# Summing 32 modulation tiles on VectorE instead of TensorE, in an 8-core block kernel

### What does this kernel compute?

```python
mod_x = (silu(c) @ ada_w + ada_b).reshape(-1, 6, D_MODEL)     # 1024 -> 6 * 1024
hx = rmsnorm(x, norm1_g) * (1 + mod_x[:, 1]) + mod_x[:, 0]
px = hx @ w_in
y_x = merge(px, mlstm_out(h_lat, ...) , shortconv(...)) @ w_o
x = x + mod_x[:, 2] * y_x
hx = rmsnorm(x, norm2_g) * (1 + mod_x[:, 4]) + mod_x[:, 3]
x = x + mod_x[:, 5] * conv_ffn(hx, w_up, ff_conv_w, ff_conv_b, w_down)
out = rmsnorm(x, final_g)
```

### What was edited?

The 24 late and 8 gate5 tiles leave the sequence of TensorE's weight tiles. They are loaded into two raw buffers of their own, `SUM_BUFS`: one new buffer, and one taken from the four, so that from the heads to the merge gates the other weights have three. VectorE multiplies each tile by the conditioning and adds up the eight row blocks; one matmul per tile with a column of ones then sums the 128 partitions. `LOADED_BEHIND` says behind which loads the tiles are loaded, `SUMMED_AT`, `SUMMED_EARLY` and `SUMMED_LATE` at which items VectorE sums them. The gate5 vector is spread over rows by a matmul of ones with a diagonal that VectorE makes. To make room, some temporaries share memory with others.

```diff
+SUMS = H * LATE + KT
+SLOTS = 6
+PER_PAIR = 2 * SUMS // H
+SUM_BUFS = (RAW - 1, RAW)
+SUMMED_AT = {("v", 6): (0,), ("v", 7): (1,), ("v", 8): (2,), ("v", 9): (3,)}
+SUMMED_EARLY = {("k", 0, 1): (4,), ("k", 0, 0): (6 - PER_PAIR, 7 - PER_PAIR)}
+SUMMED_LATE = {("k", 0, 1): (5,)}
+LOADED_BEHIND = {("q", 1): (0, 1), ("q", 0): (2 - PER_PAIR, 3 - PER_PAIR), ("o", 0): (4 - PER_PAIR, 5 - PER_PAIR),
+                 ("v", 0): (6 - PER_PAIR, 7 - PER_PAIR)}
...
-        order += [("late", 0), ("q", 0), ("o", 0), ("late", 1)]
+        order += [("q", 0), ("o", 0)]
         if g % 2 == 0:
             order += [("v", part) for part in range(PARTS["v"])]
-        items += [(kind, g, part) for kind, part in order + [("late", 2)]]
+        items += [(kind, g, part) for kind, part in order]
...
+            b = w % (RAW - 1) if 0 <= w < TILE["mgm", KT - 1] - TILE["k", 0] else n % RAW
+            table[n] = take(n, b, b)
+        for q in LOAD_SUMS.get(n, ()):
+            table[N_W + q] = take(N_W + q, SUM_BUFS[q % 2], SUM_BUFS[q % 2])
...
 # TensorE, late_columns
-                modulation_columns(("late_cols", g), mrow, 0, 2 * LATE)
+                pe.wait_ge(summed, g * GROUP)
+                for i in range(GROUP):
+                    ins = mm(ps[:, e % RING, i:i + 1], sums[:, ((g - 1) * GROUP + i) % SLOTS, :], ones[:, 0:1],
+                             start=True, stop=True)
+                ins.then_inc(full, 1)
...
 # TensorE, gate_row
-                    ins = mm(ps[:, B_T + half, :], select5[:, :], mrow5[:, half * 512:(half + 1) * 512],
+                    ins = mm(ps[:, B_T + half, :], ones[:, :], gate5_diag[:, 4 * half:4 * half + 4, :],
...
 # VectorE
+            def sum_tile(i):
+
+                w = raw(N_W + i)
+                dve.wait_ge(*loaded(N_W + i))
+                chain.step(vec.tensor_tensor(w, w, cs[:, :, 0:1].broadcast_to([P, KT, P]), ALU.mult))
+                chain.step(vec.tensor_tensor(w[:, 0:4], w[:, 0:4], w[:, 4:8], ALU.add))
+                chain.step(vec.tensor_tensor(w[:, 0:2], w[:, 0:2], w[:, 2:4], ALU.add))
+                if i >= SLOTS:
+                    dve.wait_ge(full, ENTRY["late_cols", (i - SLOTS) // GROUP + 1] + 1)
+                vec.tensor_tensor(sums[:, i % SLOTS, :], w[:, 0], w[:, 1], ALU.add).then_inc(summed, 1)
...
+                sum_tiles(g, SUMMED_EARLY.get((kind, part, g % 2), ()))
                 if kind == "v" and part == NCH - 1:
                     lo_split(n + 1 + AHEAD)
                     weighted_values(g)
+                if kind == "v":
+                    sum_tiles(g, SUMMED_AT.get((kind, part), ()))
...
+                sum_tiles(g, SUMMED_LATE.get((kind, part, g % 2), ()))
...
 # the queue of the loads
-                elif n >= RAW and i < RAW:
-                    sp.wait_ge(*lo_done(n - RAW))
+                if n == N_W + SUM_BUFS.index(RAW):
+                    sp.wait_ge(row_turned, 1)
+                if BEFORE[n] is not None:
+                    sp.wait_ge(*taken(BEFORE[n]))
```

More of the change, by code:

```diff
@@ L107, with sums_of @@
 ODD = {("k", 0): ("outer -1",), ("k", 1): ("out0 -1", "out1 -1", "norm -1"), ("q", 0): ("turn_h -1",)}
[L110 to L114, removed]
 COLS_AT = 1
 TAIL = {2: ("turn",), 3: ("outer",), 4: ("out0", "out1"), 5: ("norm",), 6: ("turn_h",)}
+def sums_of(g, which):
+    return [i for i in (PER_PAIR * (g // 2) + q for q in which) if 0 <= i < SUMS]
 def steps_behind(kind, g, part):
@@ L155, in plan @@
     for kind, g, part in HEAD_ITEMS:
-        if part == 0 or kind == "late":
-            add((kind, g, part) if kind == "late" else (kind, g), TILES.get(kind, 1), PARTS.get(kind, 1))
+        if part == 0:
+            add((kind, g), TILES.get(kind, 1), PARTS.get(kind, 1))
             assert kind != "v" or tile["v", g] % WS < WS - 1
@@ L164, in plan @@
         add(("wm", j))
-    for item in WO_ITEMS:
-        add(item)
+    for j in range(KT):
+        add(("wo", j))
     add(("a", 0))
@@ L174, in plan @@
     add(("d", FT - 1), entries=0)
+    weights = len(last)
+    for i in range(SUMS):
+        tile[("late", i // LATE, i % LATE) if i < H * LATE else ("gate5", i - H * LATE)] = weights + i
     return tile, entry, last
@@ L202, with buffers, take @@
 TILE, ENTRY, LAST = plan()
-N_ALL = len(LAST)
+N_W = len(LAST)
+N_ALL = N_W + SUMS
 DOWN = {TILE["d", f]: f for f in range(FT)}
-SHARED = [n for n in range(N_ALL) if LAST[n] is None]
-BEFORE_CONV = [TILE["late", g, 1] for g in range(H)]
+SHARED = [n for n in range(N_W) if LAST[n] is None]
+LOAD_SUMS = {TILE[kind, g]: sums_of(g, which) for (kind, odd), which in LOADED_BEHIND.items() for g in range(odd, H, 2)}
+LOAD_SUMS.update({TILE["mgm", q]: sums_of(H, LOADED_BEHIND[kind, 0]) for q, kind in ((1, "q"), (2, "o"), (3, "v"))})
+def buffers():
+    buf, before, count, user = [], {}, [], {}
+    loads = [0] * (RAW + 1 + FRAW)
+    def take(n, b, sem):
+        before[n], user[b] = user.get(b), n
+        loads[sem] += 1
+        return b, sem, loads[sem]
+    table = {}
+    for n in range(N_W):
+        i, w = n - TILE["a", 0], n - TILE["k", 0]
+        if i >= 0:
+            b = i % FRAW if i % FRAW < RAW else RAW + 1 + i % FRAW - RAW
+            table[n] = take(n, b, RAW + 1 + i % FRAW)
+        else:
+            b = w % (RAW - 1) if 0 <= w < TILE["mgm", KT - 1] - TILE["k", 0] else n % RAW
+            table[n] = take(n, b, b)
+        for q in LOAD_SUMS.get(n, ()):
+            table[N_W + q] = take(N_W + q, SUM_BUFS[q % 2], SUM_BUFS[q % 2])
+    return table, before
+BUFFER, BEFORE = buffers()
 def by_pool(n):
@@ L219, in by_pool @@
     return n == TILE["c", 0] or n > TILE["b", 0] and n % 2 == 0
-LO_POOL = [by_pool(n) for n in range(N_ALL)]
-LO_COUNT = [sum(q == LO_POOL[n] for q in LO_POOL[:n + 1]) for n in range(N_ALL)]
+LO_POOL = [by_pool(n) for n in range(N_W)]
+LO_COUNT = [sum(q == LO_POOL[n] for q in LO_POOL[:n + 1]) for n in range(N_W)]
 def need(eng, sem, count):
@@ L275, in layer @@
         cs = keep_t("cs", [P, KT, 2])
-        cs_pair = keep_t("cs_pair", [P, KT, 4], F32R)
         add_pair = keep_t("add_pair", [4, 2])
-        mrow = keep_t("mrow", [4, 2 * LATE * P])
+        sums = keep_t("sums", [P, SLOTS, P])
         cond_sb = keep_t("cond_sb", [P, KT, 2])
-        mod = keep_t("mod", [P, 5 * KT, 2])
+        mod = keep_t("mod", [P, 2 * KT, 2])
+        mod_late = keep_t("mod_late", [P, SUMS])
         gain = keep_t("gain", [P, 3, KT])
@@ L311, in layer @@
             *short, ("x_in", [P, NL, D], F32), ("junk_x", [P, D], F32), ("stat", [P, 3, NCH], F32))
-        (_, g_i, g_f, g_e, g_b, g_s, g_keep, g_one, gbias, w_keep, w_lf, w_i, w_b, w_m, w_a, w_em, mb) = scoped(
+        (_, g_i, g_f, g_e, g_b, g_s, g_keep, g_one, gbias, w_m, w_a, w_em, mb) = scoped(
             ("below_rows", [P, size_short], F32),
             *[(f"g_{n}", [64, TA], F32) for n in ("i", "f", "e", "b", "s", "keep", "one")], ("gbias", [64, 2], F32),
-            *[(f"w_{n}", [64, WIN], F32) for n in ("keep", "lf", "i", "b", "m", "a", "em")], ("mb", [64, 2], F32))
-        (a_raw, og, h_tok, h_tmp, tiny, k_raw, kc_raw, k_t, q_raw, q_c, q_t, k_tok, v_tok, vw, wgt, qs, m_bc, a_bc,
+            *[(f"w_{n}", [64, WIN], F32) for n in ("m", "a", "em")], ("mb", [64, 2], F32))
+        w_keep, w_lf, w_i, w_b = [w_raw[0:64, RAW, 2 * q:2 * q + 2, :].rearrange("p k n -> p (k n)") for q in range(4)]
+        (a_raw, og, h_tok, tiny, k_raw, kc_raw, k_t, q_raw, q_c, q_t, k_tok, v_tok, vw, wgt, qs, m_bc, a_bc,
          state) = scoped(
             ("a_raw", [P, KT, WIN], F32), ("og", [P, 2, WIN], F32), ("h_tok", [P, NB, P], F32),
-            ("h_tmp", [P, NB, P], F32), ("tiny", [P, 32], F32),
+            ("tiny", [P, 32], F32),
             ("k_raw", [P, NROW, PADW], F32), ("kc_raw", [P, TC + 2], F32), ("k_t", [P, TA], F32),
@@ L325, in layer @@
             ("a_bc", [P, 2, WIN], F32), ("state", [P, 2, VW], F32))
-        _, gth_m, br_hi, br_lo, mg_hi, mg_lo, mtmp, x_win = scoped(
-            ("below_mix", [P, KT * WIN + 2 * WIN + 2 * NB * P + 32], F32), ("gth_m", [P, KT, WIN], F32),
+        mtmp = h_tok[:, :, :].rearrange("p b n -> p (b n)")
+        _, gth_m, br_hi, br_lo, mg_hi, mg_lo, x_win = scoped(
+            ("below_mix", [P, KT * WIN + 2 * WIN + NB * P + 32], F32), ("gth_m", [P, KT, WIN], F32),
             ("br_hi", [P, KT, WIN], F32R), ("br_lo", [P, KT, WIN], F32R), ("mg_hi", [P, KT, WIN], F32R),
-            ("mg_lo", [P, KT, WIN], F32R), ("mtmp", [P, WIN], F32), ("x_win", [P, NB, D], F32))
+            ("mg_lo", [P, KT, WIN], F32R), ("x_win", [P, NB, D], F32))
         ps = ctx_.enter_context(nc.psum_tensor("ps", [P, 8, 512], F32))
-        cond_in, par_in, rows_in, rows_out, bc_in, xw_in, fin_in, gate_b_in, y_out = sems(
-            "cond_in par_in rows_in rows_out bc_in xw_in fin_in gate_b_in y_out")
+        cond_in, par_in, rows_in, rows_out, bc_in, xw_in, fin_in, y_out = sems(
+            "cond_in par_in rows_in rows_out bc_in xw_in fin_in y_out")
```

(93 more changed lines are left out.)

40 lines of the change are left out of this document (17 added, 23 removed).

### What does the profiler show before the change?

One profiled execution on the slowest core, in us unless ns is written; L12 is line 12 of the kernel. 1 busy time (PEld: TensorE's weight loads), 2 busy tenths in 40 slices (PEclk: granted clock), 3 DMA queues, 4 the chain that ended last, 5 costly groups with the idle time before them and its releaser, 6 DMA issues.

```text
span 862.9 us, 18239 instructions; the slowest of 8 cores (856.6 to 862.9 us)
## 1 busy us (share of the span) xinstructions
PE 783.5 (91%) x5996; PEld 732.5 (85%) x5996; DVE 530.0 (61%) x960; ACT 377.5 (44%) x672; POOL 544.0 (63%) x658
## 2 busy tenths in 40 slices
PE   4788998779999999999989999998989978999995
PEld 3788997769899988989989988988989968888884
DVE  3488736872172487237662477237667778878875
ACT  4587625324233244224433244224535546556553
POOL 1025668999752586156462576157446768999995
PEclk9599998999999999999999999999989979999998
DMA  8985423335563246422633247422464685777770
GB/s 257 282 267 156 148 92 122 126 120 171 114 152 31 98 126 120 50 74 98 74 126 24 99 125 122 47 74 99 147 196 149 213 274 173 220 242 250 233 229 25
DMA packets 34827, 123.99 MB, mean 144 GB/s; under 512 B 4544, under 2 KB 4704, under 8 KB 34736
## 3 DMA queue, kind: packets, MB, share of 16 engines
q1 hardware_dynamic: 32480, 116.63, 40.9%
q0 software_dynamic: 2256, 6.20, 9.7%
HBM read 122.26 MB, written 0.56 MB: 142 GB/s over the span
## 4 chain that ended last, share of the span: by engine, by line
PE 50%; POOL 27%; issue 8%; DVE 7%; DMA 4%; ACT 4%; DVEq 0%; SPq 0%; ACTq 0%; POOLq 0%
POOL f_lo L1569 14%; PE ps L451 13%; PE ps L453 13%; PE ps L452 13%; POOL w_lo L1569 11%; DMA w_raw<-in_wts 4%; PE ps L604 4%; ACT w_hi L779 2%; PE ps L489 1%; PE ps L490 1%; PE ps L588 1%; PE ps L615 1%; PE ps L594 1%; PE ps L519 1%; DVE br_lo L1384 1%
## 5 line engine op out<-in xcount | busy, mean ns | idle before, releaser
L1569 POOL TENSOR_TENSOR w_lo<-w_raw,w_hi 128x256 fp32r<-128x256 f32 x396 | 353.7, 928 | 173.8 <-ACT w_hi L779 173.4
L451 PE MATMUL ps<-h_hi,w_hi 128*128 128x256 f32 (+2 forms) x664 | 211.4, 318 | 16.7 <-POOL w_lo L1569 15.9
L452 PE MATMUL ps<-h_lo,w_hi 128*128 128x256 f32 (+2 forms) x664 | 205.9, 310 | 0.0
L453 PE MATMUL ps<-h_hi,w_lo 128*128 128x256 f32 (+2 forms) x664 | 205.7, 310 | 0.0
L779 ACT CAST w_hi<-w_raw 128x1024 fp32r<-128x1024 f32 x145 | 151.1, 1046 | 72.7 <-DMA w_raw<-in_wts 47.0
L451 PEld LDWEIGHTS ps<-h_hi,w_hi 128*128 128x128 f32 x664 | 127.7, 192 | 25.9 <-issue 19.6
L453 PEld LDWEIGHTS ps<-h_hi,w_lo 128*128 128x128 f32 x664 | 127.9, 193 | 6.3
L452 PEld LDWEIGHTS ps<-h_lo,w_hi 128*128 128x128 f32 x664 | 127.8, 192 | 6.0
L451 PE MATMUL ps<-w_hi,h_hi 128*128 128x256 f32 x320 | 92.1, 288 | 5.0 <-POOL w_lo L1569 4.6
L1063 DVE TENSOR_TENSOR w_lo<-w_raw,w_hi 128x1024 fp32r<-128x1024 f32 x46 | 59.1, 1285 | 53.8 <-ACT w_hi L779 52.4
L453 PE MATMUL ps<-w_hi,h_lo 128*128 128x256 f32 x320 | 91.5, 286 | 0.0
(11 more groups left out here) (275 smaller groups left out, 1737.1 us busy)
## 6 DMA issues: line engine op xcount, KB each, us to landing
w_raw<-in_wts SPq DMA_DIRECT2D x179, 512.0 KB, 4.2
f_raw<-in_wts SPq DMA_DIRECT2D x32, 512.0 KB, 5.8
x_in<-in_x SPq DMA_DIRECT2D x4, 512.0 KB, 8.3
x_in<-in_x SPq DMA_DIRECT2D x1, 2048.0 KB, 11.3
m_bc<-m_rows POOLq DMA_DIRECT2D x16, 128.0 KB, 8.0
a_bc<-a_rows POOLq DMA_DIRECT2D x16, 128.0 KB, 9.9
x_in<-in_ctx SPq DMA_DIRECT2D x1, 1024.0 KB, 7.3
x_win<-in_x POOLq DMA_DIRECT2D x1, 1024.0 KB, 11.6
```

The source lines that it names most:

```text
L451: mm(dst, s_hi, m_hi, start=first, stop=False)
L452: mm(dst, s_hi, m_lo, start=False, stop=False)
L453: return mm(dst, s_lo, m_hi, start=False, stop=last)
L1569: ins = gp.tensor_tensor(slots(n)[1][:, part], raw(n)[:, part], slots(n)[0][:, part].bitcast(F32), ALU.subtract)
```

### How long did it take before?

| what | before |
|---|---|
| measured time, median of three | 864.85 us |
| the profiled execution: its own time | 864.56 us |
| its span on the slowest core | 862.9 us |
| TensorE (PE) busy | 783.5 us, 91% |
| weight load (PEld) busy | 732.5 us, 85% |
| VectorE (DVE) busy | 530.0 us, 61% |
| ScalarE (ACT) busy | 377.5 us, 44% |
| GpSimd (POOL) busy | 544.0 us, 63% |
| HBM read | 122.26 MB |

### What did the forecast say?

The prediction took TensorE to bound the kernel in the head stage. From 864.85 us it took 37 us gross gain and gave back 17 (13 in the heads, 4 behind): 845 us, 8 times in 10 between 830 and 861.

### Faster or slower?

Run time went up by 2.6%.

| what | before | after |
|---|---|---|
| measured time, median | 865.42 us | 887.71 us (886.15 to 893.54) |
| ratio to before, 95% interval | 1 | 1.0264 [1.0203, 1.0325] |
| the profiled execution: its own time | 864.56 us | 889.17 us |
| its span on the slowest core | 862.9 us | 886.1 us |
| TensorE busy | 783.5 us | 766.1 us |

The kernel became slower by 22 us, where 20 us less had been forecast. TensorE lost the work that it was to lose (5,500 matmuls instead of 5,996), and the kernel still took longer.

The account below looks back on a forecast made before the run.

Parts of the forecast that it names:

- That TensorE bounds the heads: Head stage: TensorE is taken as the limit, busy 58.17 of 60 us, with VectorE busy 43.42 us there.
- The gross gain of 37 us: Whole kernel: gain from taking 32 one-tile modulations off TensorE, with their casts and splits, before any loss: 37 us.
- 25 from the late tiles: In and around the heads: 24 tiles' modulations leaving TensorE are worth 25 us.
- 8 from gate5: Behind the heads: the eight gate5 tiles leaving TensorE are worth 8 us.
- 4 from shorter splits: Output projection: with a ScalarE cast and a split gone per tile, the stage gives some 4 us more.
- 12 us of gain less 4 of cost: Behind the heads: gate5 and output projection gains, less 4 us for the norm wait, column sums and gate-row diagonal.
- The sums' length of 88 us: VectorE: product and adds estimated at 2.8 us a tile with waits, 88 us in all, most fitting in idle time.
- the term given back: 13 us for the heads: Heads: half of the gain, 13 us, let go because two sums stand ahead of VectorE's h_tok in odd heads.
- The rival in the prediction, 870 us through late sums and three buffers,: Heads: TensorE waits some 10 us per pair, 40 us over four; about 870 us. Slower by over 0.3%: 0.11.
- The feed-forward stage keeps its length: Feed-forward: length unchanged, only an earlier start, since GpSimd is busy 40.00 of 40 us there.

### Why was the prediction wrong?

**The main cause.** VectorE's sums of the modulation tiles cost the kernel 43 us: with the product and the first two adds of every sum left out, and all loads, buffers and semaphore waits kept, the kernel went from 1.0264 to 0.9767 of the time before. The 95 us of sums do not all fall into idle time. They stand in VectorE's fixed order ahead of results that TensorE needs, so in the heads TensorE waited 20.3 us for `h_tok`, the head's output that it turns (2.6 us before), and 10.5 us for the last sums, and ran at half its clock behind the longer waits (granted 0.50, the 1.2 GHz level). Two smaller causes stand beside it, each shown by a kernel that lacks it: two reused weight buffers (9.4 us) and a shift of the feed-forward's tiles in memory (7.8 us). Against these 60 us stand some 37 us gained (an estimate from the same kernels, see below).

**That TensorE bounds the heads** was right for the kernel before: it was busy 58.17 of 60 us. It was also the trap. While TensorE was the last to finish, VectorE's results came just in time behind it, and the change took work from the first and gave it to the second.

**The gross gain of 37 us** (25 from the late tiles, 8 from gate5, 4 from shorter splits) was about right. With light sums the kernel is 20 us faster than before, and that kernel still had the buffer reuse (9.4 us) and the slow splits (7.8 us) in it; 20 + 9.4 + 7.8 = 37 us, an estimate, since the two were taken off in other kernels. Its heads were 28.9 us shorter than before, where 25 had been forecast. Behind the heads 12 us of gain less 4 of cost had been forecast, 8 in all. The changed kernel shows 4 there, but with the buffer numbers, the column sums' place and the tiles' addresses mended the stretch is 67.8 us instead of 78.6, so that part too was there and was covered up.

**The sums' length of 88 us** (2.8 us times 32 is nearer 90) was near: 95 us by the trace, waits between them not counted.

**The step that failed is the term given back: 13 us for the heads.** The prediction named the right place, VectorE's `h_tok` in front of TensorE's turn, and said that not all fits. But it set the loss at half of the heads' gain, a share with no row behind it. The row at hand was that in an odd head VectorE's chain already ran over `h_tok` to TensorE's turn. Two sums stand ahead of `h_tok` in each head, some 6 us, where the removed work of TensorE is some 3. Over eight heads that is 48 us, an estimate. Measured, the sums cost 38.7 us of the heads' stage (342.6 us with them, 303.9 with them light) and 43 us of the kernel, the waits and the lower clock behind them together.

**The last sums were not seen.** TensorE's last column sums stood at the second merge-gate tile, behind two sums that VectorE begins only after head 7's convolutions. With the column sums moved four tiles on and nothing else changed, the kernel took 11.8 us less. The prediction had no term for it. These 11.8 us are a part of the 43, not a further cost.

**The rival in the prediction, 870 us through late sums and three buffers,** had the first half right. That the heads have three weight buffers cost nothing that shows: TensorE's waits there have none for a weight (6.2 us before), and with light sums and the same three buffers the heads were 28.9 us shorter than before. What cost was that two tiles, the first k and the first feed-forward one, got the buffer that the tile right before them was still using: 9.4 us less with the numbers continued.

**"The feed-forward stage keeps its length" failed too.** It took 173.0 us against 166.2. GpSimd, busy 40.00 of 40 us before, had been read as the stage's limit, whatever VectorE does. The tensors that the change adds and drops moved the feed-forward's tiles by 704 bytes, and one to three of VectorE's splits on each core then took 6 to 9.5 us instead of 1.7. With 704 unused bytes that put the tiles back, the stage took 165.8 us and the kernel 7.8 us less.

With the buffer numbers, the column sums' place and the 704 bytes mended together, and the sums as they are, the kernel takes 0.9839 [0.9803, 0.9876] of the time before. So with these three placements mended the change gains 14 us; as it was built, they cost it 37, and the sums still make TensorE wait 22.8 us for `h_tok`. The direction of the forecast holds for that kernel, and not for the one that was asked about.

### What carries over to other kernels?

Before moving work from a saturated engine to one with idle time, list, for each place where it goes, the next result of that engine that the saturated one waits for, and count the new work in full against the slack there; a share of busy time says nothing on it, and moving the work to another place in the order only moves the wait. When a ring of buffers changes its length in the middle of a kernel, write down which tile used each buffer last, at both ends of the stretch. When a change adds tensors, compare the stages that it does not touch: where one got longer, put the tiles back at their old addresses and measure.

### What did the runs show of the hardware?

A VectorE subtraction of 1,024 elements with both inputs in SBUF takes 1.2 us alone (1,224 ns, the mean of seven in the heads before) and some 1.7 us beside GpSimd's (1,695 ns in the feed-forward before), and in one case 9.24 us, with GpSimd at 0.7 us a part; it ended 1.08 us after GpSimd made a pause. By the Trainium skill (SBUF — State Buffer, "Who interferes with whom"), a VectorE instruction with two SBUF inputs contends with a GpSimd instruction that reads SBUF. By the same page of the Trainium skill ("SBUF: two separate sides"), whichever of the two starts first holds the shared ports for its whole instruction, and the other fully blocks. The traces agree that one engine can be held by the other; but VectorE was held over some 11 of GpSimd's parts and not over one, and it was so only with the tiles shifted by 704 bytes: 21 long splits on eight cores with the shift, none without it. GpSimd's unbroken parts alone do not do it: with the tiles put back it ran 20 parts from 745.77 to 762.73 us without a break, and VectorE's splits in that stretch took 1.50 and 1.42 us. That the shift decides is shown; how it does is open.

Behind idle stretches of TensorE of 5 and of 10 us the granted clock was 0.50 for the next 5 to 7 us, and the same group of three matmuls of 256 columns took 0.64 us instead of 0.36. Over the heads of the changed kernel the mean granted clock was 0.94, where the kernel before had 1.00.
